# A two-layer streaming encoder step on one Trainium2 core: norms folded into modulation and residual and joined to the feed-forward, query tiles read in place

### What is the reference?

```python
h = x * (1 + sc_m) + sh_m                      # modulation, from the conditioning vector
out = mix(h)
x = layer_norm(DN_ALPHA * x + g_m * out, ln_mix_g, ln_mix_b)
h = x * (1 + sc_f) + sh_f
u = h @ w_in                                   # 1024 -> 5632, then causal convolution of width 3
out = (silu(g) * a) @ w_out                    # 2816 -> 1024
x = layer_norm(DN_ALPHA * x + g_f * out, ln_ffn_g, ln_ffn_b)

def layer_norm(x, g, b):
    mu = mean(x); var = mean(square(x - mu))
    return (x - mu) * rsqrt(var + LN_EPS) * g + b
```

### Which lines change?

There are three parts.

1. **Norms.** `norm_stage`'s body becomes a class `Norm`. After the reciprocal of the root (now first the root, with epsilon as its bias, straight from the bank, then the reciprocal) x is multiplied by it for all 8 tiles in one instruction. Gain and bias are no longer applied there: POOL folds them into the modulation's shift and scale, and, times alpha, into the residual's scaling, which becomes an activation with scale and bias (in `ffn_stage` and, where x was saved and restored, in `down_stage`). ACT modulates all 8 tiles of a third straight into the high part, DVE modulates all 8 in f32 and subtracts; POOL subtracts nothing. The subtraction of the mean of the last third and its sum come after the first third's chain. In the last norm gain and bias are applied, 5 tiles on ACT and 3 on DVE, with a store of each share.
2. **One block with the feed-forward.** `ffn_stage` calls the norm's lists inside its own block. The first round's six units are made third by third (`ENTRY`: both weight tiles for third 0, then 1, then 2), each waiting only for its third's low part. The residual is scaled after the first gate, the first two rounds stand outside the loop, and the first two weight tiles are subtracted between the first two mean subtractions and the third.
3. **Latent attention.** A query unit is two matmuls over all 128 columns into one bank of four. The attention is written out, and in both written-out attentions PE reads the query tile in place; `qst` and POOL's copies go. In the indexed attention `q_staged` now counts bias tiles and DVE's maximum waits for it.

```diff
 down_stage:
-                nc.scalar.activation(m.xT[:, k], m.xT[:, k], ACT.Copy, scale=ALPHA).then_inc(S["scaled"], 1)
+                if restore:
+                    nc.scalar.activation(x, x, ACT.Identity, bias=m.lnp[:, 0, 3, k:k + 1], scale=m.lnp[:, 0, 2, k:k + 1]) \
+                        .then_inc(S["scaled"], 1)
 class Norm, tensor:
+        mean(0)
+        mean(1)
+        total(0)
+        mean(2)
+        total(1)
+        total(2)
 class Norm, gpsimd:
+        nc.gpsimd.memset(m.eps[:], LN_EPS).then_inc(S["folded"], 1)
+            nc.gpsimd.tensor_tensor(m.fold[:], self.scale, self.bias.unsqueeze(2).broadcast_to(twice), ALU.mult) \
+                .then_inc(S["folded"], 1)
+            pool.wait_ge(S["folded"], 2)
+            nc.gpsimd.tensor_tensor(self.shift, self.shift, m.fold[:], ALU.add).then_inc(S["folded"], 1)
+            nc.gpsimd.tensor_tensor(self.scale, self.scale, self.gain.unsqueeze(2).broadcast_to(twice), ALU.mult) \
+                .then_inc(S["folded"], 1)
+            pool.wait_ge(S["folded"], 4)
+            nc.gpsimd.tensor_scalar(self.both, self.both, ALPHA, None, ALU.mult).then_inc(S["folded"], 1)
 class Norm, sync (last norm):
+                sp.wait_ge(S["y_act"], t + 1)
+                sp.dma_start(m.d["yT"][:, 0:self.YSHARE, cols[t]], m.xT[:, 0:self.YSHARE, cols[t]]) \
+                    .then_inc(S["stored"], 16)
+                sp.wait_ge(S["y_dve"], t + 1)
+                sp.dma_start(m.d["yT"][:, self.YSHARE:KT, cols[t]], m.xT[:, self.YSHARE:KT, cols[t]]) \
+                    .then_inc(S["stored"], 16)
 class Norm, scalar:
+        def root(t):
+            act.wait_ge(S["summed"], t + 1)
+            nc.scalar.activation(self.rs[:, cols[t]], ps[:, NTOK + t, 0:NT], ACT.Sqrt, bias=m.eps[:]).then_inc(S["root"], 1)
+        def high(t):
+            act.wait_ge(S["normed"], t + 1)
...
+            for k in range(KT):
+                for s, c0, cn in segments(t):
+                    at = slice(t * NT + c0, t * NT + c0 + cn)
+                    ins = nc.scalar.activation(self.split[0][:, k, at], m.xT[:, k, at], ACT.Identity,
+                                               bias=self.shift[:, k, s:s + 1], scale=self.scale[:, k, s:s + 1])
+            ins.then_inc(S["hi"], 1)
+        square(0)
+        square(1)
+        act.wait_ge(S["folded"], self.folds)
+        root(0)
+        high(0)
+        root(1)
+        square(2)
+        high(1)
+        root(2)
+        high(2)
 class Norm, vector:
+        def normed(t):
+            dve.wait_ge(S["centred"], t + 1)
+            dve.wait_ge(S["inv"], t + 1)
+            x = m.xT[:, :, cols[t]]
+            nc.vector.tensor_tensor(x, x, spread(self.rs[:, cols[t]], KT), ALU.mult).then_inc(S["normed"], 1)
+        def modulate(t):
+            dve.wait_ge(S["normed"], t + 1)
...
+            for k in range(KT):
+                for s, c0, cn in segments(t):
+                    at = slice(t * NT + c0, t * NT + c0 + cn)
+                    ins = nc.vector.tensor_scalar(self.hT[:, k, at], m.xT[:, k, at], self.scale[:, k, s:s + 1],
+                                                  self.shift[:, k, s:s + 1], ALU.mult, ALU.add)
+            ins.then_inc(S["h"], 1)
+        centre(0)
+        centre(1)
+        if between:
+            between()
+        dve.wait_ge(S["folded"], self.folds)
+        inverse(0)
+        normed(0)
+        modulate(0)
+        centre(2)
+        low(0)
+        inverse(1)
+        normed(1)
+        modulate(1)
+        inverse(2)
+        low(1)
+        normed(2)
+        modulate(2)
+        low(2)
 ffn_stage:
+    ENTRY = [b * NTOK + t for t in range(NTOK) for b in range(2)]
+                if kind == "up" and tiles == 0 and isinstance(r, int) and r == 0:
+                    pool.wait_ge(S["u_ready"], UNITS - 1 + b)
+            def entry():
+                for unit, bank in enumerate(ENTRY):
+                    b, t = divmod(bank, NTOK)
+                    if unit < 2:
+                        pe.wait_ge(S["w_lo"], b + 1)
+                    pe.wait_ge(norm.S["low"], t + 1)
+                    mm = product(bank, b, hh, hl, slice(t * NT, (t + 1) * NT), range(KT), range(KT), KT)
+                    mm.then_inc(S["u_ready"], 1)
-            for k in range(KT):
-                nc.scalar.activation(m.xT[:, k], m.xT[:, k], ACT.Copy, scale=ALPHA).then_inc(S["scaled"], 1)
+            norm.scalar(act)
...
                     nc.scalar.activation(y[:, 1], y[:, 1], ACT.Silu).then_inc(S["silu"], 1)
+                    if tiles == 0 and isinstance(r, int):
+                        act.wait_ge(norm.S["h"], NTOK)
+                        for k in range(KT):
+                            nc.scalar.activation(m.xT[:, k], m.xT[:, k], ACT.Identity, bias=norm.bias[:, k:k + 1],
+                                                 scale=norm.gain[:, k:k + 1]).then_inc(S["scaled"], 1)
+            norm.vector(dve, first_tiles)
 attention_stage:
-                            nc.gpsimd.tensor_copy(qst[rows(u), u, 0:nq], q_of(t, u, kb)).then_inc(S["q_staged"], 1)
+                            if unrolled:
+                                pool.sem_inc(S["q_staged"], 1)
+                            else:
+                                nc.gpsimd.tensor_copy(qst[rows(u), u, 0:nq], q_of(t, u, kb)).then_inc(S["q_staged"], 1)
...
-                    pe.wait_ge(S["q_staged"], n + 1)
+                    if not unrolled:
+                        pe.wait_ge(S["q_staged"], n + 1)
...
+                    q = q_of(t, u, kb) if unrolled else qst[rows(u), u, 0:kb.nq]
...
+                    if bias_w and unrolled:
+                        dve.wait_ge(S["q_staged"], n + 1)
 even_mixer:
-                                64, lambda u: slice(0, 96), 0, osb=cq,
+                                64, lambda u: slice(0, 96), 0, osb=cq, unrolled=True,
 mla_up:
-                if n >= 2:
-                    pe.wait_ge(S["q_moved"], n - 1)
-                    pe.wait_ge(S["q_rot"], n - 1)
-                for j, (r, w0, w1) in enumerate(((slice(0, 96), 0, 96), (R, 96, 128))):
-                    for k in range(2):
-                        mm = nc.tensor.matmul(ps[r, 2 * (n % 2) + j, 0:NT], wq[:, k, h, w0:w1], cq[:, k, cols],
-                                              start=k == 0, stop=k == 1)
+                if n >= 4:
+                    pe.wait_ge(S["q_moved"], n - 3)
+                    pe.wait_ge(S["q_rot"], n - 3)
+                for k in range(2):
+                    mm = nc.tensor.matmul(ps[:, n % 4, 0:NT], wq[:, k, h], cq[:, k, cols], start=k == 0, stop=k == 1)
```

More of the change, by code:

```diff
@@ L286, in norm_stage @@
+def norm_stage(m, layer, part, split=None, final=False, ahead=()):
+    nc = m.nc
     with ExitStack() as c:
-        rs = m.sb("rs" + tag, [P, N], c)
-        cols = [slice(t * NT, (t + 1) * NT) for t in range(NTOK)]
+        norm = Norm(m, layer, part, m.sb(f"rs{layer}{part}", [P, N], c), split, final, ahead)
         with nc.Block() as block:
@@ L291, in _ @@
             def _(pe):
[L292 to L302 removed]
+                norm.tensor(pe)
@@ L336, in low @@
-            def low(eng, t):
-                eng.wait_ge(S["hi"], t + 1)
-                eng.tensor_tensor(split[1][:, :, cols[t]], m.hT[:, :, cols[t]], split[0][:, :, cols[t]].bitcast(F32),
-                                  ALU.subtract)
-            if split:
-                @block.gpsimd
-                def _(pool):
-                    for tile, _, loaded, high, split_done in ahead:
-                        if high is not None:
-                            pool.wait_ge(loaded, 16)
-                            nc.gpsimd.tensor_copy(high, tile).then_inc(split_done, 1)
-                    for t in range(NTOK - 1):
-                        low(pool, t)
@@ L453, in walk, with ffn_stage @@
             downs += kind == "down"
-def ffn_stage(m, layer, hh, hl, ring, ctx):
+def ffn_stage(m, layer, hh, hl, ring, ctx, norm):
     nc, ps, d = m.nc, m.ps, m.d
@@ L486, in rounds @@
             body(0)
+        if entry:
+            body(1)
+            first = 2
         if count - first == 1:
@@ L495, in _ @@
         def _(sp):
+            norm.sync(sp)
             for kind, j, n, f, tiles, downs in plan.walk():
@@ L589, in body @@
                     slots = [plan.slot(j + k) for k in range(n)]
+                    if kind == "up" and tiles == 0 and isinstance(r, int) and r == 0:
+                        return entry()
                     if kind == "down" and f == 3 and isinstance(r, int) and r == 0:
@@ L601, in body @@
                                     wait(pe, S["added"], downs * KT * NTOK - UNITS + bank + 1)
+                                elif tiles == 0 and isinstance(r, int):
+                                    pe.wait_ge(S["u_moved"], ENTRY.index(bank) + 1)
                                 else:
@@ L615, in body @@
                                 mm.then_inc(S["down_ready"], 1)
-                rounds(pe, kind, n, body, False)
```

(18 more changed lines are left out.)

202 lines of the change are left out of this document (102 added, 100 removed).

### Where does the old version spend its time?

The page is one execution under the profiler, slowest core; times in us unless marked ns, Lnnn a source line. Parts: engine busy times, 40 slices in busy tenths (PEclk is TensorE's granted clock), DMA queues, the critical chain, the costliest instruction groups (busy, mean ns, idle before and its releaser), DMA issues. The chain is left out here.

```text
span 3280.5 us, 45882 instructions
## 1 busy us (share of the span) xinstructions
PE 2981.4 (91%) x17073; PEld 2580.9 (79%) x17073; DVE 1510.9 (46%) x2666; ACT 961.4 (29%) x1923; POOL 442.0 (13%) x506
## 2 busy tenths in 40 slices
PE   7999999989699999999959887598969999999997
PEld 3567447777699999999848466376849999999995
DVE  1024446534554352534433688563354534535344
ACT  1113233222521120202132566565143202212122
POOL 0000001000211111111010000474021111111110
PEclk8998889989799999999979999799889999999998
DMA  8430000010111111111111132400201111111111
GB/s 327 145 114 1 20 7 1 1 45 19 36 46 41 52 39 52 42 51 40 30 51 54 52 129 78 121 1 8 104 13 51 41 50 45 41 50 38 54 40 59
DMA packets 50341, 179.35 MB, mean 55 GB/s; under 512 B 6040, under 2 KB 12760, under 8 KB 45048
## 3 DMA queue, kind: packets, MB, share of 16 engines
q1 hardware_dynamic: 47856, 173.85, 16.1%
q10 hardware_dynamic: 2344, 3.61, 0.6%
HBM read 163.31 MB, written 13.51 MB: 54 GB/s over the span
## 5 line engine op out<-in xcount | busy, mean ns | idle before, releaser
L566 PE MATMUL ps<-t_hh,t_wh 128*128 128x352 f32 x2112 | 683.5, 324 | 67.1 <-DVE t_wlo L655 67.1
L566 PE MATMUL ps<-t_hl,t_wh 128*128 128x352 f32 x2112 | 678.9, 321 | 0.0
L566 PE MATMUL ps<-t_hh,t_wlo 128*128 128x352 f32 x2112 | 678.4, 321 | 0.0
L655 DVE TENSOR_TENSOR t_wlo<-t_wraw,t_wh 128x1024 fp32r<-128x1024 f32 (+2 forms) x152 | 164.7, 1085 | 793.3 <-POOL t_wh L543 792.4
L566 PEld LDWEIGHTS ps<-t_hh,t_wh 128*128 128x128 f32 x2112 | 397.8, 188 | 68.2 <-DVE t_wlo L655 68.2
L635 ACT ACTIVATE t_u<-ps 128x352 f32<-128x352 f32 (+1 forms) x352 | 124.3, 390 | 948.3 <-PE ps L566 886.9
L566 PEld LDWEIGHTS ps<-t_hl,t_wh 128*128 128x128 f32 x2112 | 398.5, 189 | 0.0
L566 PEld LDWEIGHTS ps<-t_hh,t_wlo 128*128 128x128 f32 x2112 | 397.5, 188 | 0.0
L566 PE MATMUL ps<-t_sh,t_wh 128*128 128x352 f32 x1056 | 341.4, 323 | 2.2 <-DVE t_xT L726 1.7
L566 PE MATMUL ps<-t_sh,t_wlo 128*128 128x352 f32 x1056 | 340.9, 323 | 0.0
L566 PE MATMUL ps<-t_sl,t_wh 128*128 128x352 f32 x1056 | 340.9, 323 | 0.0
(11 more groups left out here) (289 smaller groups left out, 4805.7 us busy)
## 6 DMA issues: line engine op xcount, KB each, us to landing
t_wraw<-in_wfi SPq DMA_DIRECT2D x88, 512.0 KB, 3.6
t_wada<-in_wada SPq DMA_DIRECT2D x32, 1024.0 KB, 6.4
t_bdsa<-in_wada SPq DMA_DIRECT2D x32, 512.0 KB, 5.3
t_wraw<-in_wfo SPq DMA_DIRECT2D x32, 384.0 KB, 3.1
t_wraw<-in_wfo SPq DMA_DIRECT2D x32, 320.0 KB, 2.9
t_bdsa<-in_wo SPq DMA_DIRECT2D x15, 512.0 KB, 5.1
t_xT<-in_xT SPq DMA_DIRECT2D x1, 4224.0 KB, 20.0
x_scratch<-t_xT SPq DMA_DIRECT2D x1, 4224.0 KB, 18.2
```

The lines of the kernel that those rows point to most:

```text
L566: mm = nc.tensor.matmul(ps[:, bank, 0:NT], w[:, b, k], x[:, slots[k], cols], start=k == n == 0, stop=k == total - 1 and n == 2)
L655: nc.vector.tensor_tensor(wlo[:, b, 0:k], raw[:, b, 0:k], wh[:, b, 0:k].bitcast(F32), ALU.subtract) \
```

### How fast was the old version?

| | us |
|---|---|
| median of 3 runs (lowest, highest) | 3278.21 (3278.18, 3282.56) |
| the profiled execution | 3282.24 |
| its span in the trace | 3280.5 |
| PE busy | 2981.4 (91%) |
| DVE, ACT, POOL busy | 1510.9, 961.4, 442.0 |
| mean granted clock of PE | 0.944 of 2.4 GHz |

### Did it help?

New time over old: 0.9778, so faster.

The changed kernel takes 3209.7 us (median of 4 runs, 3201.2 to 3211.7); the kernel before, run beside it, 3280.4 (4 runs, 3278.2 to 3284.7). The ratio is 0.9778, its 95% interval 0.9756 to 0.98. The forecast was 3208 us. In the profiled executions the span goes from 3280.5 to 3209.6 us, 70.9 less, where the sum of the prediction said 70.

What follows compares the result with a forecast made beforehand. PE was taken to bound the up-projection and attentions, a DVE and ACT chain the norms. Terms -32, -2, -9, -31, +1, +3 sum to -70 us: 3282.2 to 3212, then 4.0 lower for the median, 3208; range 3192 to 3228.

Steps and rivals of the forecast that it cites:

- Up-projection, -32 predicted: Latent attention's up-projection: 24 units lose 4 PE records each at 0.323 us, plus 1 us at half clock; 32 us go.
- Rival (d): Up-projection: saves nothing since the weights' columns set its pace; 3240 us, chance 0.03.
- Latent attention, -2 predicted: Latent attention: of PE's 4.1 us idle, 2 us go without POOL's query copy and with loops written out.
- Rival (b): Latent attention's opening: the clock comes up early, 8 us; 3200 us, chance 0.08.
- rival (e): Written-out latent attention stays at half clock, making the kernel slower; 3298 us if 90 us do, chance 0.03.
- Indexed attention, -9 predicted: Indexed attention: PE no longer waits for POOL's query copy; 9 us go, between 4 and 13.
- The 8.5 us go: Indexed attention: PE's 8.5 us of waiting in 11 places for POOL's query copy disappear.
- Rival (a): Indexed attention gives nothing: POOL's bias tile delays DVE and the wait reappears as ACT; 3217 us, chance 0.13.
- Norm and entry, -31 predicted: Norm with the first six feed-forward units: sixth unit moved at 67.3 us, not 82.9; 15.5 us a layer, 31 in two.
- Rival (c): Feed-forward entry gives half: low parts come later, units 2 to 5 run after the chain; 3224 us, chance 0.08.
- Other norms, +1 and +3 predicted: Norms without feed-forward units behind them: the one before the odd mixer 1 us longer, the last norm 3 us longer.
- Two of its signs: Up-projection period of 2.2 to 2.3 us; last norm's last activation 45 to 46 us after PE's start.

Runs made afterwards that it cites:

- query4: Changed kernel with each query unit made by four matmuls over weight columns 0:64 and 64:128 instead of two over 128: 3202.3 us.
- query_96_32: Changed kernel with each query unit made by four matmuls over weight columns 0:96 and 96:128, on separate rows of one bank: 3239.3 us.
- mla_loops: Changed kernel with the latent attention back in hardware loops and with POOL's copy of the query tile: 3212.3 us.
- dsa_copy: Changed kernel with POOL's copy of the query tile, and PE's wait for it, put back in the indexed attention alone: 3216.6 us.
- entry_tiles: Changed kernel with the first six feed-forward units in the old order, three thirds of weight tile 0, then of tile 1: 3227.5 us.
- old_final: Changed kernel with the last norm alone as in the kernel before: 3208.8 us.
- combo_query4: Changed kernel with the last third in two halves, the last norm's old order and four query matmuls over halves of 64 columns: 3191.0 us.

### Why the prediction held, and where it did not

**Up-projection, -32 predicted, -31.9 measured.** The size held, the reason only in part. The price of a record, 0.323 us, was read from matmuls of 96 and of 32 columns that run one after another; the prediction counted four of eight as removed. query4 has eight and is no slower. What the change takes away is a split that can't run side by side. The price was mixed, too: records of one width begin 0.295 us apart, and the rest stands where the width changes. Of the 1.50 us that a period lost at the end of the stage (3.54 to 2.05), four records are 1.18, and 0.32 are changes of width that are gone (96, 32, 128 columns before, 128 throughout now). The prediction took 2.25 us for every period, from rows of the stage's end; it is 2.05 there and 2.38 in the middle, where a query of 128 columns stands between keys of 64 and the kernel before took 3.66. So a period lost 1.50 us in 8 units, and 1.28 in the middle where 1.29 was predicted, while the first two periods, at half clock, gave 0.97 and 1.09 us and not the extra 1 us that was taken for them. The errors cancel, which is luck. Rival (d), which the load columns would have given, is refuted: the loads fell from 28.8 to 23.7 us, and the stage by 32, and query_96_32, which loads as many columns as the changed kernel, needs 91.

**Latent attention, -2 predicted, -1.2 measured.** The number is close by luck. PE's idle time fell by 2.1 us, as predicted, and taking the copy away with the loops gives 2.5 us (mla_loops); but the attention itself takes 178.2 us against 177.6 before, since the stretch at half clock is some 27 us in the changed kernel and 17 in the profile before. That is 0.6 us more; the other way go 1.8 us behind it (150.1 us to the norm, 151.9 before), where nothing was changed; the changed kernel's variants with the same code have 324.6 to 328.6 us for the whole, so the profile's 328.3 is at their upper end. The variants that don't reverse the blocks show 20 to 27 us at half clock in the opening, mostly 24. Neither the old attention (27) nor the old pace of the up-projection (24) brings it back to 17 by itself; why the kernel before has less, in one trace of it, is open. Rival (b), an earlier clock, is refuted, and rival (e) did not come: of the 178 us, 27 are at half clock, not 90.

**Indexed attention, -9 predicted, -11.7 measured.** The mechanism held: POOL's wait is gone, ACT's grew (5.5 us with the copy, 8.0 without), and the copy is worth 10.4 us. Two steps were mis-sized. "The 8.5 us go", less what comes back: 2.5 of 9.7 us came back in ACT's row, PE's idle time fell by 6.7 us, and another 3.6 us went from its busy time, which no wait shows. And the clock was left out: the kernel before runs some 15 us of this attention at half clock and the changed one 7, as dsa_copy does; half of the 8 us between them, 4 us, is what that is worth at most, an estimate. With the copy at that clock PE stood longer for POOL (9.7 us against 8.5), and dsa_copy is only 1.3 us shorter than the kernel before. Rival (a) is refuted: DVE was named as waiting for POOL for 7.9 us in 7 places, and behind the two longest of them (1.6 and 2.7 us) PE did not stand; near the others it stood for 0.3 us at most, the stage's first slot apart.

**Norm and entry, -31 predicted, -31.6 measured.** The last low part at 56.3 predicted, 56.5 measured; the sixth unit at 67.3 predicted, 66.5 and 67.2 measured. The clock's price at unit 4 was a little low (2.4 us; unit 4 took 6.9 us, not 3.8: 3.1). ACT's scaling of the residual took 9.37 us and not 7.9 (scale and bias are now read from memory), and the second round of moves stands bunched behind it at 2433.87, 17.4 us after the sixth unit's; PE did not wait. entry_tiles shows half of the gain to be the order of the units. Rival (c) is refuted by 66.5.

**Other norms, +1 and +3 predicted, +1.1 and +4.5 measured.** The last norm's term was too small by 1.5 us, though its mechanism was right: the third subtraction stands behind DVE's modulations of the first third (at 3179.5, 19.6 us after the first; the prediction had 18.9), PE idles 5.0 us before the last sum, and the root and the multiplication stand behind that. The prediction's own steps give +3.4, of which it took 3; the other 1.1 us are a last sum of 7.44 us where it had 7.1, and for the most part the hand-overs, 0.02 to 0.05 us each in the chain, which it counted in the entry but not here. old_final shows that the order is what costs.

Some figures of the prediction don't follow from its own steps. The last norm at full clock would be +1.0 us, not +2.2. The entry's bounds of 24 and 36 come out as 23 and 38, and the indexed attention's 13 stands as 12 in the sum of the lower ends. None of them moves the forecast. Two of its signs failed: the period is 2.05 and 2.38 us and not 2.2 to 2.3, and the last activation comes 46.8 us after PE's start and not 45 to 46.

### What carries over to other kernels?

Look at what an idle time does to the clock behind it, not only at its length: here some 3.7 us less waiting was worth 5 to 6 us a layer, and a chain's last part is worth splitting so that the next engine never stops. Sum a matmul's cost from records of the same width and in the same company; products of 64 columns beside products of 64, and 128 beside 128, were 0.33 us a unit cheaper than mixed ones. And a reordering that pays where there is work behind the chain (the entries, -16 us) can cost where there is none (the last norm, +4.5).

### What did the runs show that was not expected?

Two f32 products of 64 columns each, on the two halves of a bank, ran side by side: 8 records in 1.40 us, with four of 128 columns at 1.35. Products of 96 and 32 columns did not (2.65 us), whether their rows overlapped or not.

A change of width costs: the period was 2.38 us (128-column queries, 64-column keys) or 2.40 (64-column queries, 128-column values) and 2.04 or 2.05 with one width, so about 0.17 us for each of the two changes in a period. With 96, 32 and 128 columns in turn (query_96_32) the three changes cost 0.32 us of 3.54 together. The Trainium skill (TensorEngine Tiling (Array Packing), Key Properties) states that changing the tiling mode drains the engine; this case agrees in so far as a change of width costs time, these 0.17 us; that the width is the mode, and the drain itself, no run here shows.

A latent attention that begins with its largest block stayed at 2.4 GHz through a start that otherwise sent PE to 1.2 GHz for 17 to 27 us (combo_query4 has 20, the kernel before 17); 10 us of that came back behind its end.
